# Convolution groups one slot closer, casts of w_up in quarters over fourteen tiles, and convolution rows loaded three blocks further ahead

**Trace summary.** How to read it: one execution, slowest core, us unless ns; L and a number is a source line. 1 busy time by engine, 2 the same in 40 slices (tenths; PEclk the granted TensorE clock), 3 DMA queues, 4 the chain that set the end, 5 groups by cost and what they waited for, 6 DMA issues and landing times.

```text
span 4472.3 us, 65028 instructions; the slowest of 8 cores (4412.8 to 4472.3 us)
## 1 busy us (share of the span) xinstructions
PE 4126.6 (92%) x22538; PEld 2226.7 (50%) x22538; DVE 2067.7 (46%) x3834; ACT 1478.1 (33%) x2369; POOL 770.8 (17%) x864
## 2 busy tenths in 40 slices
PE   5889899999956869999989999999999999999999
PEld 2444446555522324444434455555555555555555
DVE  1222235555532434545445445555555555555554
ACT  3334422222221323333424333333333333333333
POOL 1001113323222323333333310000000000000000
PEclk9999999999978989999999999999999999999999
DMA  7566666767398786656464571111111111111101
GB/s 156 149 163 153 142 164 200 217 175 217 133 249 104 137 120 151 167 123 174 118 163 127 149 222 48 48 48 48 48 48 48 48 48 48 48 48 44 43 34 39
DMA packets 480224, 515.52 MB, mean 115 GB/s; under 512 B 382178, under 2 KB 403682, under 8 KB 462784
## 3 DMA queue, kind: packets, MB, share of 16 engines
q1 hardware_dynamic: 434256, 340.10, 30.3%
q0 software_dynamic: 45648, 171.27, 14.7%
HBM read 344.64 MB, written 196.67 MB: 121 GB/s over the span
## 4 chain that ended last, share of the span: by engine, by line
PE 79%; DMA 10%; SPq 4%; DVE 3%; issue 2%; ACT 1%; POOL 0%; DVEq 0%; ACTq 0%; POOLq 0%
PE pb L270 54%; PE pb L448 14%; PE pb L271 8%; DMA cr<-crs 4%; PE pb L343 3%; DMA hs<-xr 3%; DMA crs<-cout 3%; SPq L1108 2%; SPq L1096 1%; DMA xb<-x 1%; SPq L1087 1%; PE pb L284 0%; DVE nr L621 0%; ACT sig L500 0%; SPq L1120 0%
## 5 line engine op out<-in xcount | busy, mean ns | idle before, releaser
L800 DVE SCALAR_TENSOR_TENSOR cc<-pb,FT,cc 128x257 f32<-128x257 f32 (+1 forms) x1408 | 584.2, 478 | 407.3 <-ACT cc L577 406.0
L270 PE MATMUL pb<-n2w,wgt 128*128 128x257 bf16 x4928 | 640.5, 274 | 3.8 <-DVE actf L822 3.8
L448 PE MATMUL pb<-wdn,actf 128*128 128x512 bf16 x2816 | 610.4, 379 | 0.0
L270 PE MATMUL pb<-n2w,wvl 128*128 128x512 bf16 x2464 | 591.7, 380 | 1.8 <-DVE cc L800 1.8
L270 PEld LDWEIGHTS pb<-n2w,wgt 128*128 128x128 bf16 x4928 | 482.4, 98 | 139.9 <-issue 4.0
L448 PEld LDWEIGHTS pb<-wdn,actf 128*128 128x128 bf16 x2816 | 275.4, 98 | 332.4
L867 POOL TENSOR_TENSOR rstd<-ms,mhalf 128x1 f32<-128x1 f32 (+1 forms) x144 | 88.2, 613 | 1907.1 <-DVE ms L860 1314.5
L575 ACT ACTIVATE cc<-pb,FT 128x256 f32<-128x256 f32 x352 | 199.3, 566 | 509.1 <-PE pb L271 509.1
L270 PEld LDWEIGHTS pb<-n2w,wvl 128*128 128x128 bf16 x2464 | 241.1, 98 | 220.5 <-issue 2.0
L270 PE MATMUL pb<-cboT,wB 128*128 128x512 bf16 x896 | 220.2, 387 | 103.3 <-DMA cboT<-sr 103.3
L270 PE MATMUL pb<-nT,wGB 128*128 128x512 bf16 x896 | 229.1, 398 | 65.2 <-DVE gA L752 65.2
(11 more groups left out here) (133 smaller groups left out, 5509.8 us busy)
## 6 DMA issues: line engine op xcount, KB each, us to landing
crs<-cout SPq DMA_DIRECT2D x16, 2064.0 KB, 11.4
nT<-nts SPq DMA_DIRECT2D x32, 1024.0 KB, 8.3
toe<-wpt SPq DMA_DIRECT2D x32, 1024.0 KB, 6.9
xr<-x SPq DMA_DIRECT2D x64, 512.0 KB, 5.2
hs<-xr POOLq DMA_DIRECT2D x64, 512.0 KB, 6.1
hr<-hs SPq DMA_DIRECT2D x64, 512.0 KB, 3.3
out<-hr POOLq DMA_DIRECT2D x64, 512.0 KB, 2.9
xb<-x SPq DMA_DIRECT2D x15, 2048.0 KB, 16.4
```

What stands on the lines that cost most here:

```text
L270: pe.matmul(ps, lhsT=lhsT(kb), rhs=rhs(kb), start=(kb == 0), stop=False)
L448: ins = pe.matmul(pb[:], lhsT=actf[:, (NFB * t + fb) % NA, j * 128:(j + 1) * 128], rhs=wdn[fb // 8][:, fb % 8, half * T:(half + 1) * T], s ...
L800: dve.scalar_tensor_tensor(out=c[:, a:b], in0=ps[:, lo:lo + b - a], scalar=w, in1=c[:, a:b], op0=ALU.mult, op1=ALU.add).then_inc(*V.step(key))
```

**Starting point.**

| | us |
|---|---|
| Median of 3 runs | 4488.24 (4464.76 to 4499.91) |
| Profiled execution | 4473.36 |
| Its span, slowest of 8 cores | 4472.3 (4412.8 to 4472.3) |
| Busy: PE / DVE / ACT / POOL | 4126.6 / 2067.7 / 1478.1 / 770.8 |
| Chain that ended last: PE / DMA / SyncE's queue | 79% / 10% / 4% |
| Store of cout to crs, 16 times | 11.4 (median) |

**Reference program.**

```python
D_MODEL, BATCH, SEQ, FFN_DIM = 1024, 16, 4096, 2816      # float32 in and out
n = rms_norm(x, norm1_g)
z_u, z_v, z_a, z_g, z_ga, z_gb = split(n @ w_in)           # six blocks of 1024 columns
# A: LayerNorm of gelu(z_v), a 128x128 matrix over positions for each of 8 head groups
y_a = spatial_gating(gelu(z_u), gelu(z_v), ...) @ w_a_out
# B: GLU, depthwise conv over 31 positions, LayerNorm, swish
y_b = silu(layer_norm(depthwise_conv(z_a * sigmoid(z_g), cv_dw_w))) @ w_b_out
h = x + (sigmoid(z_ga) * y_a + sigmoid(z_gb) * y_b) @ w_o
gate, val = split(rms_norm(h, norm2_g) @ w_up)             # 2 x 2816 columns
h = h + (gelu(depthwise_conv(gate, ffn_dw_w)) * val) @ w_down
out = rms_norm(h, final_g)
```

**Modification.** Three things move. A channel group of the convolution starts every 13 slots of the second sweep, from slot 17, where it was every 14 from slot 19; its 11 slots are the same. The last one ends in slot 222 of 256 instead of 239. The eight rows of w_up are cast in 32 quarters and, with the 22 rows of w_down, issued four to a tile after every second merge from tile 1 on, where two whole rows stood between the last merge and the stores of each tile. In SyncE's queue, at the turn of the sweeps, the four weights come ahead of nT; in the third sweep the first three blocks of cr of tile t + 2 are asked for in the round of tile t + 1, ahead of its ya, and no longer after the loads of x.

```diff
--- before.py
+++ after.py
@@ -217,7 +217,7 @@
         for ch in range(NCH):
             k = 14 * ch
             for s, n in enumerate((1, 1, 1, 2, 1, 1, 2, 1, 1, 2, 1)):
-                CONV[16 + 14 * ch + 3 + s] = list(range(k, k + n))
+                CONV[16 + 13 * ch + 1 + s] = list(range(k, k + n))
                 k += n
 
         def strips(q, p0):
@@ -946,7 +946,7 @@
                     pool.dma_start(out=yas.ap()[t], in_=yo[t % 2][:]).then_inc(*YST[t % 2].step(t, 16))
 
 
-                ups = [(wb_up, w_up.ap()[0], r, 0, 2 * FFN) for r in range(8)] + [(wb_dn, w_down.ap()[0], r, 0, D) for r in range(22)]
+                ups = [(wb_up, w_up.ap()[0], r, c, FFN // 2) for r in range(8) for c in range(0, 2 * FFN, FFN // 2)] + [(wb_dn, w_down.ap()[0], r, 0, D) for r in range(22)]
 
                 def tail3(t, j):
                     q, i = TILES[t]
@@ -978,12 +978,11 @@
                             power(("vrs3", t + 1, ob // 2), ("vr3", t + 1, ob // 2), vrs[:, ob // 2:ob // 2 + 1], vr[:, ob // 2:ob // 2 + 1], 1)
                         if ob:
                             merge(t, ob - 1)
+                        if t and ob % 2 and 4 * (t - 1) + ob // 2 < len(ups):
+                            dst, src, row, c0, nco = ups[4 * (t - 1) + ob // 2]
+                            cast(CASTF, dst, src, (row,), c0, nco, c0)
                         if t and ob == 1:
                             n2st(t - 1, 3)
-                    for k in range(2):
-                        if 2 * t + k < 30:
-                            dst, src, r, c0, nco = ups[2 * t + k]
-                            cast(CASTF, dst, src, (r,), c0, nco)
                     for j in range(4):
                         tail3(t, j)
                         if j:
@@ -1114,12 +1113,12 @@
                     load_cr(0, j)
                 for rep, src in ((lg_rep, cv_ln_g), (lb_rep, cv_ln_b)):
                     sp.dma_start(out=rep[:], in_=bass.AP(src, 0, [[0, 128], [1, D]])).then_inc(*REP3.step("all", 16))
-                load_nt("s3", 0, ("u", N - 2, 7))
                 sp.wait_ge(*CAST.upto("all"))
                 for i, (w, src, c0) in enumerate(((wGA, wb_g, 0), (wGB, wb_g, D), (wA, wb_a, 0), (wB, wb_b, 0))):
                     sp.dma_start(out=w[:], in_=wcols(src, 0, 8, c0, D)).then_inc(*W3[i].step("w", 16))
+                load_nt("s3", 0, ("u", N - 2, 7))
+                load_cr(0, 3)
                 load_nt("s3", 1, ("u", N - 1, 7))
-                load_cr(0, 3)
 
                 sp.wait_ge(*P.upto(("mix", N - 1, 7)))
                 load_ya(0)
@@ -1131,12 +1130,15 @@
                 sp.wait_ge(*YST[1].upto(N - 1))
                 sp.dma_start(out=g2_rep[:], in_=bass.AP(norm2_g, 0, [[0, 128], [1, D]])).then_inc(*REP3B.step("all", 16))
                 sp.dma_start(out=wO[:], in_=wcols(wb_o, 0, 8, 0, D)).then_inc(*W3[4].step("w", 16))
+                for j in range(3):
+                    load_cr(1, j)
                 for t in range(N):
                     if t + 1 < N:
-                        for j in range(4):
-                            load_cr(t + 1, j)
-                            if j < 2:
-                                load_x(t + 1, j)
+                        load_cr(t + 1, 3)
+                        load_x(t + 1, 0); load_x(t + 1, 1)
+                        if t + 2 < N:
+                            for j in range(3):
+                                load_cr(t + 2, j)
                         load_ya(t + 1)
                         load_cbo(t + 1)
                         for j in (2, 3):
```

**Forecast.** TensorE should be the limit in the third sweep, idling most around the turn into it. Gains of 65, 45 and 40 us less 15 make 135, 4488 to about 4353; predicted 4355 us, range 4305 to 4425.

**Effect.** New time over old: 0.9607, so faster.

The changed kernel takes 0.9607 times as long as the one before (95% interval 0.9533 to 0.9681): some 176 of 4485 us less, about 4309 us, where 4355 was forecast. Its profiled execution took 4300.82 us, three others 4290.75, 4296.76 and 4341.61. Some executions, of this kernel and of the one before, had one die or both slowed at a lower granted clock; they are left out of every ratio and time here.

The account below looks back on a forecast made before the run.

Parts of the forecast that it names:

- Convolution ends 17 slots earlier, about 40 us: Second sweep: convolution ends about 40 us earlier at 2.35 us a slot, so cr and four weights load under the last tiles.
- the 65 predicted: Turn from second to third sweep: of 95 us TensorE idle up to 1454, 65 us are taken back.
- Each wait for cout grows by about 2.35 us, of which the banks hide half: 15 us: Second sweep: DVE's 13 waits for the store of cout grow by 31 us in all; after hiding, 15 us are lost.
- Of 19, 38 and 9 us idle in the first tiles, back 45: Third sweep, tiles 0 to 2: quartered casts keep stores of hs short and cr no longer waits for them; 45 us back.
- Later tiles 4 us each, 40 in all: Third sweep, the ten tiles after the first ones: 4 us back in each, 40 us together.
- the way to a slower kernel, 4515 us: Cout waits reach TensorE in full (31 us), spread w_up casts lengthen stores, turn gains nothing: 4515 us; slower given 0.02.

**Why the prediction was right in direction and range, and where its sum went wrong.**

The forecast was 4355 us (4305 to 4425), about 3% faster; measured were about 4309 us, 0.9607 of the time before (0.9533 to 0.9681), just inside the lower bound; three of the four executions, at 4290.8, 4296.8 and 4300.8 us, lie below it. The terms were off by more than the sum: tiles gave back 107 us more than forecast, the turn and the second sweep 66 us less. That the total came into the range owes something to luck.

**The main cause** of the gain is that the casts of w_up no longer land in one burst at the end of a tile, together with the loads of the convolution's rows going out ahead of the waits for stores. In the third sweep a tile now takes 69.1 us with TensorE busy throughout; before, the first four took 398 us together and the eleven after 75.2 on average. That is 191.6 us, and both moves are needed. The casts alone gave 0.9834 of the time before, the new order of the loads in SyncE's queue alone 1.0000, and both without the closer slots 0.9563. With the casts alone no tile stalls long, but each stays at 75 to 79 us behind the late rows (DVE waited 170.1 us for them). With the order alone most later tiles reach 69 us, but the first four take 464 us, as beside the two whole rows the transposes to cboT land in 52 us at the median of the slowest core (11 to 28 on the others), and the stores of n2s and hs in 23 and 42.

**Place, not amount.** Two kernels with both moves and without the closer slots show it. With eight quarters of w_up a tile, the bytes of two rows, one behind each merge, the kernel took 4284 and 4324 us; with the same eight in a burst ahead of the tile's stores 4438 to 4448 us. In the burst the transposes that the next tile waits for landed in 26.9 us at the median instead of 6.1, and DVE waited 107.5 us for stores of n2s instead of 15.5, in 1370 to 1800 us. How the loss divides between these two ways was not separated. The cut into quarters takes part of it: in a burst, the first four tiles took 352 to 365 us over the cores with quarters and 407 to 464 with whole rows, and 276 with quarters spread.

The Trainium skill, on the page "DMA: Bandwidth & Descriptors", section "Queues, rings and completion order", says that each DMA engine takes turns between the queues that have work for it, one packet at a time. The traces agree in so far as transposes on SyncE's queue took over four times as long to land (26.9 us against 6.1) beside a burst of casts and stores on GpSimd's, with no wait of the program between the issue and the landing.

**"Convolution ends 17 slots earlier, about 40 us"** is the step that failed. The last evacuation came at 1242.2 us instead of 1232.7. A group has to leave the single buffer cout before the next can enter, so the distance from store to store is the group's evacuations and its store: 25.7 and 12.0 us (means), 38.4 in all with little else, where 14 slots a group had taken 37.4 (25.4 and 11.6). With half of the store behind the wait (half of the convolution's result left out) the store took 10.5 us and the distance 36.6. So closer slots shortened nothing. The 40 us were too many besides: 2.35 us was reckoned over all slots alike, and the slots that moved hold no convolution; the 33 of them behind the last group took 61 us, 1.8 each, so 17 would be worth 31 us. The weights and rows did load under these, and the way from the last u matmul to the first matmul with w_o shrank from 121.8 to 95.3 us, 26.5 and not the 65 predicted. With only the slots put back the kernel took 4282 to 4288 us, and its first w_o matmul came 12.4 us earlier: this part of the change costs a little.

**"Each wait for cout grows by about 2.35 us, of which the banks hide half: 15 us"** (the banks take TensorE's results until DVE fetches them) was right in mechanism and too small. DVE's waits grew by 43 us (54.6 to 97.6), not 31, and TensorE's behind them by 29.6 (13.4 to 43.0), so the banks hid a third and not half. The clock fell besides: the granted clock of the sweep was 0.96 after and 0.99 before, and TensorE's busy time in it grew by some 13 us. Together they are the 42.4 us by which the second sweep became longer, against the 15 of the forecast.

**"Of 19, 38 and 9 us idle in the first tiles, back 45"** named the right thing and mis-sized it. Tiles 0 to 3 gave back 121.6 us. The 43 us of idle time from 1370 to 1454 were counted with the turn between the sweeps, though they lay behind tile 0's burst, and idle time was taken against a busy time of 71 to 72 us that was itself stretched by a granted clock of 0.83 to 0.91; at 1.00 the tile's work is 69.1 us.

**"Later tiles 4 us each, 40 in all"** had the right mechanism, a late load of cr, the convolution's rows, behind stores and loads of x. It measured 70 us, 6.4 in each of eleven distances: beside the 4 to 5 us without work, such a tile's matmuls were stretched from 69.0 to 70.6 us (granted clock 0.97), and that came back too.

Of the way to a slower kernel, 4515 us, half came: the waits for cout reached TensorE with 29.6 us, close to the 31 that it named. The other half did not: the stores of hs beside the spread casts landed in 5.7 us at the median of 1370 to 1800 us (10.8 before), and the turn did gain.

**What to carry to other kernels.**

Look at what a burst of background transfers lands on, not only at how much it moves: eight casts of 352 KB a tile, in seven tiles, cost nothing that the trace shows one by one and some 120 to 160 us in a row, ahead of stores and beside transposes that the next tile needs. Two causes that hold up the same tiles in turn have to be removed together; each alone here showed 0 or 1.7%, and both 4.4%. Starting groups closer gives nothing while they share one buffer whose store must land: first compare the start-to-start time in the trace with the evacuations plus the store, and with TensorE's own work in it.

**What was not expected of the hardware.**

- Two whole rows of w_up landed in 20 to 29 us (median of each core) in the kernel before and in 35 to 54 us with the new order of SyncE's queue alone, on all eight cores. In the stretch 1475 to 1555 of the latter's slowest core the DMA engines were busy throughout and moved only 89 GB/s, with four transposes landing in 52.6 us at the median, where the kernel with eight quarters spread over the tile moved 188 GB/s. Why both sides slow each other so much was not isolated.
- Half of the store of cout, 1032 KB, with an equal transfer right behind it on the same queue, landed in 9.1 us at the median (10.5 on average); the whole 2064 KB took 11.7 (12.0).
- A wait costs TensorE twice: the first tiles of before had 71.8 to 72.1 us of busy time at a granted clock of 0.82 to 0.91, those of after 69.0 at 1.00, for the same matmuls. The tiles of before held 19 to 44 us of waits.
